# A two-layer hybrid diffusion step on one core: decay tables made in the projection, modulation pieces behind the heads, shorter attention units, merges that begin with the gate chunk

## The chip, the cores and the metric

The kernel runs on one core of one Trainium2 chip, in float32. The metric is device time in microseconds (us) of one execution. The inputs lie in HBM; all state between stages stays on the chip.

## The reference

Two trunk layers with the same shape run on 128 context tokens and 256 latent tokens, so on three tiles of 128 tokens. What matters here is one layer's token mixing:

```python
mod = jax.nn.silu(cond) @ lw['w_mod'] + lw['b_mod']
h = rmsnorm(x, lw['norm1']) * (1 + sc1) + sh1
proj = h @ lw['w_in']
# A: retention, 4 heads, decays from log_sigmoid(ret_decay), forward and backward
a = einsum('bhqd,bhkd->bhqk', qc, kc) * intra        # intra = exp(log_gamma * distance)
o = einsum('bhqk,bhkv->bhqv', a, vc) + einsum('bhqd,bhdv->bhqv', qc, s) * q_dec
o_ret = rmsnorm(or_f + flip(or_b), lw['ret_norm']) * jax.nn.silu(r_g)
# B: differential attention, 8 heads, two softmax halves
p = jax.nn.softmax(s, axis=-1)
wts = p[:, :, 0] - lam * p[:, :, 1]
# C: gated delta rule (not touched by the change)
merged = einsum('blnw,nwd->blnd', branches, lw['w_branch'])
m = sum(sigmoid(m_g) * merged, axis=2) @ lw['w_out']
```

After it come a second norm, a product-key expert layer over 16384 experts, and for both groups a last norm.

## The kernel before

A layer is a row of stages, each a block of five instruction streams (SP for transfers, TensorE or PE, ScalarE or ACT, VectorE or DVE, GpSimd or POOL) with a barrier behind it. There are no queues that reorder: what stands in the code is the order on the engine, and semaphores tie the engines together. The stages of a layer are `stage_mod`, `stage_norm`, then for each of the three branches a projection, the mixer and a `stage_merge`, then `stage_out`, a norm and `stage_experts`. A loop runs them for both layers.

**Products in split form.** Every product of a projection or merge is float32 in three parts: high times high, high times low, low times high. Weights come in chunks of 1024 x 512, in four quarters. For each of the chunk's eight tiles ACT writes the high part (`act_high`, one of four buffers), POOL subtracts to get the low part, and PE runs nine matmuls of 512 columns. `act_split` walks the chunks: it splits tiles 4 to 7 of this chunk and 0 to 3 of the next, then calls `use`, which takes the finished banks. `pe_project` is the loop on PE.

**stage_project** writes a branch's projection and rotates queries and keys on DVE (`rope`) beside the later chunks. For retention it has a part of four chunks (queries, keys, values) and a part of two chunks (gates, through Silu).

**stage_retention** transposes queries and keys, then on DVE waits for all loads, computes the logarithms of the decays (`log1p_parts`), weights the gates and adds three of eight modulation pieces. ACT makes the decay tables with 16 exponentials of 128 columns and 8 short ones. Then four heads follow: PE multiplies, ACT copies three blocks (`L742` to `L744`), DVE adds the scaled state parts (`L806`). A modulation piece (`pe_mod`, `dve_mod`) is a 256-column slice of the adaLN vector for the layer's later stages: eight matmuls on PE, then four additions on DVE out of the same bank, so piece after piece. One stands in each head, one behind the last; then the states and the store of the states, which ends the stage.

**stage_diff** has 24 units (3 tiles of 8 heads). In each, PE makes two score blocks (128 columns in the first tile, 384 in the others), DVE takes the maxima, ACT the exponentials with their sums, DVE combines the two halves into weights, PE turns the weights and multiplies them with the values, DVE copies the result out. Every third unit carries a modulation piece.

**stage_merge** turns the branch output (24 transposes, six banks; ACT and DVE split each bank into high and low) and then runs four chunks: gate, branch, gate, branch.

Of the kernel before, what the change touches and what calls it, by code (L numbers as in the profile page):

```python
# [11 lines left out]
ALU = mybir.AluOpType  # L12
# [133 lines left out]
def build(nc, I, O, debug=None):  # L146
    ctx = ExitStack()
    with ctx:
# [118 lines left out]
        def act_split(act, s, base, chunks, use, more=False, loop=True):  # L267
# [75 lines left out]
        def pe_transpose_tokens(pe, src, ready, turned):  # L343

            for t in range(TILES):
                pe.wait_ge(ready, t + 1)
# [12 lines left out]
        def act_turned_high(act, dst, s, full=False):  # L359
            for n in range(2 * TILES):  # L360
# [5 lines left out]
                nc.scalar.activation(features_view(dst, n), PS[n].rearrange("p (k n) -> p k n", k=4), ACT.Copy)\  # L366
                    .then_inc(s["turned_high"], 1)

        def dve_turned_low(dve, high, low, s, banks=range(2 * TILES)):
            for n in banks:  # L370
                dve.wait_ge(s["turned_high"], n + 1)
                nc.vector.tensor_tensor(features_view(low, n), PS[n].rearrange("p (k n) -> p k n", k=4),
                                        features_view(high, n).bitcast(F32), ALU.subtract).then_inc(s["turned_low"], 1)
# [193 lines left out]
        def stage_project(l, parts, turn):  # L567
# [3 lines left out]
            s = signals(STREAM + "banks_free done chain")  # L571
# [4 lines left out]
            with nc.Block(no_gpsimd_drain=True) as block:  # L576
                @block.sync
                def _(sp):
                    base = 0
# [11 lines left out]
                def _(act):  # L591
                    act.sem_inc(s["banks_free"], 2)
                    base = 0
                    for _, chunks, dst, func in parts:
                        def use(i, j):
                            for t in range(TILES):
# [5 lines left out]
                        base += chunks  # L602

# [5 lines left out]
                def _(dve):  # L609
                    clear_last_stage(dve, s)  # L610
                    c = Chain(dve, s["chain"])
                    for part in range(2):

                        dve.wait_ge(s["banks_free"], 2 + (part + 1) * turn_chunks // 2)
                        rope(dve, c, lambda t: PRJ[:, t, part * half:(part + 1) * half], table, groups, dim, TMP)

# [64 lines left out]
        def stage_retention(l):  # L681
            s = signals(MOD_SIGNALS + "loads chain squares mean root lgin lgexp lg tables transposed copied scores masked"
# [3 lines left out]
            DT = UP[:, 3072:4608].rearrange("p (h a n) -> p h a n", h=R_HEADS, a=3)  # L686
            AT = UP[:, 4608:5888].rearrange("p (b n) -> p b n", b=2)
            E2 = UP[:, 5888:6400].rearrange("p (h n) -> p h n", h=R_HEADS)
# [5 lines left out]
            LG, LZ, LS, LT = SM[:, 0:8], SM[:, 8:16], SM[:, 16:24], SM[:, 24:32]  # L694
            DEC = SM[:, 32:80].rearrange("p (g n) -> p g n", g=8)
# [3 lines left out]
            with nc.Block(no_gpsimd_drain=True) as block:  # L699
                @block.sync  # L700
                def _(sp):
                    sp.dma_start(LG, I["ret_decay"][l].rearrange("d h -> (d h)").partition_broadcast(P))\
# [1770 lines left out]
```

## Time and profile before

| what | value |
|---|---|
| median of 3 runs | 4626.7 us (4624.5 to 4637.73) |
| profiled execution | 4621.84 us, span 4620.0 us |
| PE busy | 3935.6 us, 85% |
| DVE busy | 2747.9 us, 59% |
| ACT busy | 1552.8 us, 34% |
| POOL busy | 1693.3 us, 37% |
| modulation pieces, issue to landing | 5.2 us median, 1024 KB each |

Busy shares are means over stages with different limits; they say which engine works most and not what an edit is worth. Matmuls are pipelined, so PE's 85% is not a share of its peak.

### The profile page before, as it was taken

The numbers are of one execution on the slowest core, as the hardware profiler recorded it, in microseconds if no ns is written. First come the engines' busy times: TensorE is split into PE (matmuls) and PEld (weight loads), VectorE is DVE, ScalarE is ACT, GpSimd is POOL, SyncE is SP. The second block draws the span as 40 slices with busy tenths as digits, with TensorE's granted clock in tenths as the row PEclk, the third lists the DMA queues.
The fourth block names the chain that finished last, engine by engine and source line by source line (L and its number), as shares of the span: only waits on it lengthen the run. The fifth ranks groups of instructions, "written<-read, shape, count | busy, mean of one in ns | idle before, by whom it ended". The sixth has DMA issues, their size and how long they took to land. (4 is left out here: it accounts for less than half of the span.)

```text
span 4620.0 us, 62027 instructions
## 1 busy us (share of the span) xinstructions
PE 3935.6 (85%) x20616; PEld 3269.5 (71%) x20616; DVE 2747.9 (59%) x5936; ACT 1552.8 (34%) x3206; POOL 1693.3 (37%) x1392
## 2 busy tenths in 40 slices
PE   5788798787889979999867887987877899799998
PEld 3567487566688868888645665875666888688876
DVE  3212646564268976668932135565643688766698
ACT  2334433222331282224423344332223313722244
POOL 2245154333433303344432441533433333043453
PEclk7899798897989999999978998988888999999999
DMA  5333232001328829999753332310012388399997
GB/s 199 120 119 111 92 116 78 6 6 37 123 96 302 319 103 352 354 351 370 295 181 119 119 120 101 111 65 5 6 55 106 106 324 294 121 357 353 356 372 275
DMA packets 335078, 819.39 MB, mean 177 GB/s; under 512 B 29548, under 2 KB 109500, under 8 KB 332732
## 3 DMA queue, kind: packets, MB, share of 16 engines
q1 hardware_dynamic: 258772, 530.74, 32.5%
q0 software_dynamic: 73728, 268.47, 15.5%
q10 hardware_dynamic: 2304, 16.78, 0.9%
q8 instruction: 142, 2.33, 0.2%
q14 instruction: 132, 1.08, 0.1%
HBM read 791.15 MB, written 24.74 MB: 177 GB/s over the span
## 5 line engine op out<-in xcount | busy, mean ns | idle before, releaser
L293 POOL TENSOR_TENSOR weight_ring_low<-weight_ring,weights_high 128x512 fp32r<-128x512 f32 x608 | 800.6, 1321 | 1271.2 <-ACT weights_high L265 1270.6
L2065 PE MATMUL bank<-work,weight_ring 128*128 128x256 f32 x4096 | 905.1, 379 | 1.6 <-ACT gates_z L2165 1.6
L2065 PEld LDWEIGHTS bank<-work,weight_ring 128*128 128x128 f32 x4096 | 777.1, 190 | 111.3 <-issue 1.9
L265 ACT ACTIVATE weights_high<-weight_ring 128x512 fp32r<-128x512 f32 x608 | 378.7, 631 | 800.8 <-PE bank L318 547.7
L317 PE MATMUL bank<-weights_high,h_features_high 128*128 128x512 f32 x960 | 385.2, 401 | 52.0 <-POOL weight_ring_low L293 34.1
L2081 PE MATMUL bank<-expert_low,expert_gates_split 128*128 128x512 f32 x1024 | 401.2, 392 | 0.0
L318 PE MATMUL bank<-weights_high,h_features_low 128*128 128x512 f32 x960 | 380.7, 397 | 0.0
L321 PE MATMUL bank<-weight_ring_low,h_features_high 128*128 128x512 f32 x960 | 380.2, 396 | 0.0
L317 PEld LDWEIGHTS bank<-weights_high,h_features_high 128*128 128x128 f32 x960 | 184.7, 192 | 105.3 <-POOL weight_ring_low L293 60.4
L2337 DVE TENSOR_TENSOR expert_gates_split<-work,expert_gates_split 128x256 fp32r<-128x256 f32 x256 | 108.8, 425 | 244.9 <-ACT expert_gates_split L2151 240.5
L2143 ACT ACTIVATE expert_high<-weight_ring 128x1024 fp32r<-128x1024 f32 x128 | 134.5, 1052 | 352.9 <-DMA weight_ring<-in_peer_v_dram 343.9
L334 PE MATMUL bank<-h_features_high,weights_high 128*128 128x384 f32 x640 | 219.9, 344 | 20.3 <-POOL weight_ring_low L293 10.1
L2080 PE MATMUL bank<-expert_high,expert_gates_split 128*128 128x512 f32 x512 | 216.1, 422 | 19.8 <-DVE expert_low L2331 15.2
L2081 PEld LDWEIGHTS bank<-expert_low,expert_gates_split 128*128 128x128 f32 x1024 | 193.6, 189 | 36.1
L2080 PE MATMUL bank<-h_features_high,expert_gates_split 128*128 128x512 f32 x512 | 214.1, 418 | 5.3 <-DVE expert_gates_split L2337 5.3
L335 PE MATMUL bank<-h_features_low,weights_high 128*128 128x384 f32 x640 | 217.4, 340 | 0.0
L338 PE MATMUL bank<-h_features_high,weight_ring_low 128*128 128x384 f32 x640 | 217.3, 339 | 0.0
L321 PEld LDWEIGHTS bank<-weight_ring_low,h_features_high 128*128 128x128 f32 x960 | 184.3, 192 | 39.6
L318 PEld LDWEIGHTS bank<-weights_high,h_features_low 128*128 128x128 f32 x960 | 184.7, 192 | 37.7
L2143 ACT ACTIVATE h_features_high<-weight_ring 128x1024 fp32r<-128x1024 f32 x128 | 134.6, 1052 | 219.5 <-DMA weight_ring<-in_peer_v_dram 204.1
L2134 ACT ACTIVATE work<-bank 128x512 f32<-128x512 f32 x128 | 75.3, 588 | 389.7 <-PE bank L2065 389.7
L2082 PE MATMUL bank<-expert_high,expert_gates_split 128*128 128x512 f32 x512 | 201.5, 393 | 0.0
(405 smaller groups left out, 8267.7 us busy)
## 6 DMA issues: line engine op xcount, KB each, us to landing
weight_ring<-in_peer_u_columns_dram SPq DMA_DIRECT2D x256, 512.0 KB, 6.3
weight_ring<-in_peer_v_dram SPq DMA_DIRECT2D x256, 512.0 KB, 5.7
weight_ring<-in_w_in_dram SPq DMA_DIRECT2D x208, 512.0 KB, 5.3
weight_ring<-in_w_mod_dram SPq DMA_DIRECT2D x32, 1024.0 KB, 5.2
weight_ring<-in_w_branch_dram SPq DMA_DIRECT2D x48, 512.0 KB, 6.7
weight_ring<-in_w_mod_dram SPq DMA_DIRECT2D x32, 512.0 KB, 6.1
weight_ring<-in_peer_wq_dram SPq DMA_DIRECT2D x32, 512.0 KB, 5.8
merged<-gate_matrix_rest SPq DMA_DIRECT2D x32, 512.0 KB, 8.4
```

Source lines behind the costliest of these rows:

```text
L265: nc.scalar.activation(WH[:, k % HIGHS, :], RW[:, j, k, :], ACT.Copy).then_inc(s["high"], 1)
L293: ops.tensor_tensor(RWL[:, j, k, :], RW[:, j, k, :], WH[:, k % HIGHS, :].bitcast(F32), ALU.subtract)\
L317: nc.tensor.matmul(PS[3 * j + t], xh[:, k, rows], WH[:, k % HIGHS, :], start=(k == 0), stop=False)
L318: mm = nc.tensor.matmul(PS[3 * j + t], xl[:, k, rows], WH[:, k % HIGHS, :], start=False, stop=False)
L321: mm = nc.tensor.matmul(PS[3 * j + t], xh[:, k, rows], RWL[:, j, k, :], start=False, stop=(k == KT - 1))
L334: nc.tensor.matmul(out, WH[:, k % HIGHS, cols], HTH[:, k, :], start=(k == 0), stop=False)
L335: mm = nc.tensor.matmul(out, WH[:, k % HIGHS, cols], HTL[:, k, :], start=False, stop=False)
L338: mm = nc.tensor.matmul(out, RWL[:, j, k, cols], HTH[:, k, :], start=False, stop=(k == KT - 1))
L2065: mm = nc.tensor.matmul(PS[4 + p % 2][:, b * DENSE:(b + 1) * DENSE], UR[:, q % RB, k * P:(k + 1) * P], HTF[:, k, :], start=(k == 0), stop= ...
L2080: nc.tensor.matmul(out, wh, hi[:, cs], start=(n == 0), stop=False)
L2081: nc.tensor.matmul(out, wh, lo[:, cs], start=False, stop=False)
L2143: nc.scalar.activation(VHI[n % 4], UR[:, q % RB, :], ACT.Copy).then_inc(s["v_high"], 1)
```

## The change

Four edits are made together.

1. `stage_project` for retention gets the decays: SP loads them first, DVE computes the logarithms behind the rotation, ACT takes the first exponential between the two parts and makes the tables of two heads before each of the two gate chunks is taken out.
2. `stage_retention` loses that work. Its DVE begins with the table masks; no modulation piece stands before head 0 or inside a head: two stand behind head 1, two behind head 2, four behind head 3. Gate weighting comes after head 1's evacuation, the state keys after head 0's. The head mean and the head norm stand before the last two and before the last piece.
3. `stage_diff` folds the negative scale into the query copy, so that a minimum gives the bias directly and each half signals by itself. The first softmax half is no longer normalised before the sum; the output copy scales instead. Two VectorE operations of a unit are gone.
4. `stage_merge` writes its four products out, lets ACT split the first gate tiles before it evacuates the transposes, and turns the last of six banks only after the first gate product. `stage_out` and the merges no longer wait for a DVE signal before the first transposes.

```diff
-        def act_split(act, s, base, chunks, use, more=False, loop=True):
+        def act_split(act, s, base, chunks, use, more=False, loop=True, begun=lambda: None):
             if base == 0:
                 act_high(act, s, 0, 0, 0, range(HIGHS))
+            begun()
...
+        def dve_decays(dve, c, s):
+            dve.wait_ge(s["decays"], 16)
+            c.link(nc.vector.tensor_scalar(DECAY_LS, DECAY_L, -1.0, None, ALU.mult))
+            nc.vector.tensor_tensor(DECAY_LT, DECAY_L, DECAY_LS, ALU.min).then_inc(s["lgin"], 1)
+            dve.wait_ge(s["lgexp"], 1)
+            c.link(nc.vector.tensor_scalar(DECAY_L, DECAY_L, 0.0, None, ALU.min))
+            w1, w2, w3 = SM[:, 80:88], SM[:, 88:96], SM[:, 96:104]
+            log1p_parts(dve, c, DECAY_LZ, w1, w2, w3, None)
+            nc.vector.tensor_tensor(DECAY_L, DECAY_L, w3, ALU.subtract).then_inc(s["lg"], 1)
+        def act_decays(act, s, heads):
+            act.wait_ge(s["lg"], 1)
+            for h in heads:
+                f, b = DECAY_L[:, h:h + 1], DECAY_L[:, R_HEADS + h:R_HEADS + h + 1]
+                nc.scalar.activation(DECAY_T[:, h, 1, :], TRI[:, TRI_POS, :], ACT.Exp, scale=f)
...
+                for g in (h, R_HEADS + h):
+                    nc.scalar.activation(DECAY_P[:, g, :], POS[:, 0:6], ACT.Exp, scale=DECAY_L[:, g:g + 1])
...
                         def use(i, j):
+                            if decays and base:
+                                act_decays(act, s, range(2 * j, 2 * j + 2))
...
+                        if decays and base < total:
+                            act.wait_ge(s["lgin"], 1)
+                            nc.scalar.activation(DECAY_LZ, DECAY_LT, ACT.Exp).then_inc(s["lgexp"], 1)
...
+            pieces_after = ((), (0, 1), (2, 3), range(4, PIECES))
...
-                        dve_mod(dve, c, s, 3 + h, MP)
...
                         dve.sem_inc(s["evacuated"], 1)
+                        if h == 0:
+                            state_keys()
+                        if h == 1:
+                            weighted_gates()
+                        if h + 1 < R_HEADS:
+                            for m in pieces_after[h]:
+                                dve_mod(dve, c, s, m, MP)
+                    for m in pieces_after[-1]:
                         dve_mod(dve, c, s, m, MP)
+                        if m == PIECES - 3:
+                            dve_head_mean(dve, s, R_DV, COLS, range(TILES), TILES * R_HEADS)
+                        if m == PIECES - 2:
+                            dve_head_norm(dve, c, s, R_DV, COLS, lambda t, g: Z[:, t, g * R_DV:(g + 1) * R_DV], range(TILES), 0)
...
-                            c.mark(nc.vector.tensor_reduce(MX[:, u, p:p + 1], PS[4 + 2 * (u % 2) + p][:, 0:b - a], AX, ALU.max))
-                        c.sync()
-                        nc.vector.tensor_scalar(MX[:, u, :], MX[:, u, :], -scale, None, ALU.mult).then_inc(s["maxes"], 1)
+                            nc.vector.tensor_reduce(MX[:, u, p:p + 1], PS[4 + 2 * (u % 2) + p][:, 0:b - a], AX, ALU.min)\
+                                .then_inc(s["maxes"], 1)
...
-                        nc.vector.tensor_copy(H[:, t, h * P:(h + 1) * P], PS[2][:, 0:P]).then_inc(s["ocopy"], 1)
+                        nc.vector.tensor_scalar(H[:, t, h * P:(h + 1) * P], PS[2][:, 0:P], RR[:, u, 0:1], None, ALU.mult)\
+                            .then_inc(s["ocopy"], 1)
...
-                        c.link(nc.vector.tensor_scalar(pp[:, 1, 0:b - a], pp[:, 1, 0:b - a], SS[:, u, 1:2], None, ALU.mult))
...
+            turn_banks = (3, 4, 5, 6, 7, 6)
+            late = 2 * TILES - 1
...
+                    for n in range(late):
+                        turn(n)
+                    for i in range(chunks):
+                        product(i, 0, HTH, HTL)
+                        if i == 0:
+                            pe.wait_ge(s["turned_low"], 4)
+                            turn(late)
+                        product(i, 1, OTH, OTL)
...
+                    act_split(act, s, 0, 2 * chunks, use,
+                              begun=lambda: act_turned_high(act, OTH, s, tiles=range(late), banks=turn_banks))
```

How the order moves, at three places. First VectorE in the attention stage, one plain unit of 384 columns (the weights operation, then the reductions, the copy of the unit before and the small steps up to the next weights operation), before:

```order
L996 SCALAR_TENSOR_TENSOR weight_ring<-weight_ring,small 128x384
L975 TENSOR_REDUCE small<-bank 128x1 x2
L977 TENSOR_SCALAR small<-small 128x2
L982 COPY h_tokens<-bank 128x128
L990 RECIPROCAL small<-small 128x2
L991 TENSOR_TENSOR small<-small 128x1
L993 TENSOR_SCALAR weight_ring<-weight_ring,small 128x384
```

and with the change:

```order
L1021 SCALAR_TENSOR_TENSOR weight_ring<-weight_ring,small 128x384
L1000 TENSOR_REDUCE small<-bank 128x1 x2
L1006 TENSOR_SCALAR h_tokens<-bank,small 128x128
L1015 RECIPROCAL small<-small 128x2
L1016 SCALAR_TENSOR_TENSOR small<-small 128x1
```

Seven operations have become five: the negation of the maxima and the scaling of the second half are gone. Second, ScalarE from the start of a merge to its first sigmoids, before:

```order
L366 ACTIVATE branch_features_high<-bank 128x4x128 x6
L265 ACTIVATE weights_high<-weight_ring 128x512 x12
L1726 ACT_TABLE_LOAD
L1726 ACTIVATE work<-bank 128x512 x3
L265 ACTIVATE weights_high<-weight_ring 128x512 x16
```

and with the change:

```order
L265 ACTIVATE weights_high<-weight_ring 128x512 x4
L368 ACTIVATE branch_features_high<-bank 128x4x128 x5
L265 ACTIVATE weights_high<-weight_ring 128x512 x8
L368 ACTIVATE branch_features_high<-bank 128x4x128
L1785 ACT_TABLE_LOAD
L1785 ACTIVATE work<-bank 128x512 x3
```

The first four weight splits now stand ahead of five evacuations, and the sixth stands behind the gate chunk. Third, VectorE in retention with the change, from the evacuation of the last head (L822) to the end; L443 and L444 are the additions of one modulation piece, L711 the head norm:

```order
L822 SCALAR_TENSOR_TENSOR h_tokens<-bank,small,h_tokens 128x256 x4
L443 TENSOR_TENSOR gdn_states<-gdn_states,bank 2x256 x3
L444 TENSOR_TENSOR gdn_states<-gdn_states,bank 2x256
L443 TENSOR_TENSOR gdn_states<-gdn_states,bank 2x256 x3
L444 TENSOR_TENSOR gdn_states<-gdn_states,bank 2x256
L700 TENSOR_SCALAR small<-small 128x12
L443 TENSOR_TENSOR gdn_states<-gdn_states,bank 2x256 x3
L444 TENSOR_TENSOR gdn_states<-gdn_states,bank 2x256
L707 RECIPROCAL small<-small 128x12
L711 SCALAR_TENSOR_TENSOR h_tokens<-h_tokens,small,gates_z 128x256 x12
L443 TENSOR_TENSOR gdn_states<-gdn_states,bank 2x256 x3
L444 TENSOR_TENSOR gdn_states<-gdn_states,bank 2x256
```

Before, one piece stood behind the last evacuation (L806) and the norm was the last thing of all:

```order
L806 SCALAR_TENSOR_TENSOR h_tokens<-bank,small,h_tokens 128x256 x4
L441 TENSOR_TENSOR gdn_states<-gdn_states,bank 2x256 x3
L442 TENSOR_TENSOR gdn_states<-gdn_states,bank 2x256
L660 TENSOR_SCALAR small<-small 128x12
L667 RECIPROCAL small<-small 128x12
L671 SCALAR_TENSOR_TENSOR h_tokens<-h_tokens,small,gates_z 128x256 x12
```

Three more pieces have moved behind the last head, and the last of them behind the norm.

## Rows read from the trace of the kernel before

**Rows 1.** Window of one attention stage: length, busy of PE, PEld, DVE, ACT, POOL, then PEclk, DMA share, GB/s.
```profile
440.00:560.00 120.00, 78.07 (x481) 51.21 (x482) 81.43 (x261) 57.46 (x199) 4.14 (x4) 0.77 0.36 119
```

**Rows 2.** Timeline of the first retention projection: start, length, engine, line, operation.
```profile
157.43 0.49 PE L317 MATMUL bank<-weights_high,h_features_high 128*128 128x512 f32 x1 [0.34 <-issue]
...
160.58 0.63 ACT L265 ACTIVATE weights_high<-weight_ring 128x512 fp32r<-128x512 f32 x1 [0.16 <-issue]
```

**Rows 3.** Timeline of the first retention stage, PE, DVE and ACT.
```profile
183.95 0.17 DVE L760 TENSOR_SCALAR small<-small 128x8 f32<-128x8 f32 x1 [69.01 <-DMA weight_ring<-in_state_ret_dram]
...
189.00 3.35 DVE L770 TENSOR_TENSOR gates_z<-gates_z,small 128x3072 f32<-128x3072 f32 x1
...
193.80 1.61 ACT L729 ACTIVATE small<-positions,small 128x6 f32<-128x6 f32 x8
...
198.02 1.89 PE L430 MATMUL bank<-weight_ring,conditions 128*2 128x256 f32 x16 [1.97 <-DVE gdn_states L442]
...
210.71 0.69 PE L849 MATMUL bank<-work 128*128 128x256 f32 x2
...
215.95 1.79 DVE L806 SCALAR_TENSOR_TENSOR h_tokens<-bank,small,h_tokens 128x256 f32<-128x256 f32 x4 [3.55 <-ACT h_tokens L744]
...
217.85 0.70 PE L849 MATMUL bank<-work 128*128 128x256 f32 x2 [0.93 <-DVEq L810]
...
240.60 0.42 DVE L442 TENSOR_TENSOR gdn_states<-gdn_states,bank 2x256 f32<-2x256 f32 x1
...
242.33 4.84 DVE L671 SCALAR_TENSOR_TENSOR h_tokens<-h_tokens,small,gates_z 128x256 f32<-128x256 f32 x12
```

**Rows 4.** DMA issues, the first of the first merge stage: count, size, us to landing.
```profile
weight_ring<-in_w_in_dram SPq DMA_DIRECT2D x1, 512.0 KB, 3.8
```

**Rows 5.** Timeline of the first merge stage, then the start of the third.
```profile
252.51 5.37 PE L350 MATMUL bank<-triangles,h_tokens 128*128 128x128 f32 x24 [6.12 <-DVEq L224]
...
258.42 2.17 ACT L265 ACTIVATE weights_high<-weight_ring 128x512 fp32r<-128x512 f32 x4
...
260.43 0.50 PE L317 MATMUL bank<-weights_high,h_features_high 128*128 128x512 f32 x1 [2.55 <-POOL weight_ring_low L293]
...
261.49 0.63 PE L318 MATMUL bank<-weights_high,h_features_low 128*128 128x512 f32 x1
...
264.87 0.40 PE L317 MATMUL bank<-weights_high,h_features_high 128*128 128x512 f32 x1
...
265.11 0.40 PE L318 MATMUL bank<-weights_high,h_features_low 128*128 128x512 f32 x1
...
278.91 0.49 PE L317 MATMUL bank<-weights_high,branch_features_high 128*128 128x512 f32 x1 [0.24 <-issue]
...
296.22 0.49 PE L317 MATMUL bank<-weights_high,h_features_high 128*128 128x512 f32 x1 [0.70 <-issue]
...
1131.60 4.59 PE L350 MATMUL bank<-triangles,h_tokens 128*128 128x128 f32 x24 [9.46 <-DVEq L224]
...
1138.80 0.80 PE L317 MATMUL bank<-weights_high,h_features_high 128*128 128x512 f32 x1 [2.60 <-POOL weight_ring_low L293]
```

**Rows 6.** Timeline of VectorE in the first attention stage: a 128-column unit, then 384-column units.
```profile
468.23 0.28 DVE L993 TENSOR_SCALAR weight_ring<-weight_ring,small 128x128 f32<-128x128 f32 x1
...
513.16 0.62 DVE L996 SCALAR_TENSOR_TENSOR weight_ring<-weight_ring,small 128x384 f32<-128x384 f32 x1
...
517.65 0.62 DVE L996 SCALAR_TENSOR_TENSOR weight_ring<-weight_ring,small 128x384 f32<-128x384 f32 x1
...
518.19 1.02 DVE L975 TENSOR_REDUCE small<-bank 128x1 f32<-128x384 f32 x2
...
519.58 0.29 DVE L982 COPY h_tokens<-bank 128x128 f32<-128x128 f32 x1 [0.17 <-PE bank L1054]
...
520.17 0.42 DVE L993 TENSOR_SCALAR weight_ring<-weight_ring,small 128x384 f32<-128x384 f32 x1
...
520.63 0.62 DVE L996 SCALAR_TENSOR_TENSOR weight_ring<-weight_ring,small 128x384 f32<-128x384 f32 x1
```

More of the change, by code:

```diff
@@ L357, in build, with act_turned_high @@
         HTF = BIG[:, 0:KT * DEC_SEQ].rearrange("p (k n) -> p k n", k=KT)
-        def act_turned_high(act, dst, s, full=False):
-            for n in range(2 * TILES):
+        def act_turned_high(act, dst, s, full=False, tiles=range(2 * TILES), banks=range(2 * TILES)):
+            for n in tiles:
                 act.wait_ge(s["turned"], n + 1)
@@ L365, in act_turned_high, with dve_turned_low @@
                                          ACT.Copy)
-                nc.scalar.activation(features_view(dst, n), PS[n].rearrange("p (k n) -> p k n", k=4), ACT.Copy)\
+                nc.scalar.activation(features_view(dst, n), PS[banks[n]].rearrange("p (k n) -> p k n", k=4), ACT.Copy)\
                     .then_inc(s["turned_high"], 1)
-        def dve_turned_low(dve, high, low, s, banks=range(2 * TILES)):
-            for n in banks:
+        def dve_turned_low(dve, high, low, s, tiles=range(2 * TILES), banks=range(2 * TILES)):
+            for n in tiles:
                 dve.wait_ge(s["turned_high"], n + 1)
-                nc.vector.tensor_tensor(features_view(low, n), PS[n].rearrange("p (k n) -> p k n", k=4),
+                nc.vector.tensor_tensor(features_view(low, n), PS[banks[n]].rearrange("p (k n) -> p k n", k=4),
                                         features_view(high, n).bitcast(F32), ALU.subtract).then_inc(s["turned_low"], 1)
@@ L681, in stage_retention @@
         def stage_retention(l):
-            s = signals(MOD_SIGNALS + "loads chain squares mean root lgin lgexp lg tables transposed copied scores masked"
+            s = signals(MOD_SIGNALS + "loads chain squares mean root transposed copied scores masked"
                            " out intra evacuated kd states statecopy stored")
@@ L837, in _ @@
                     scores(0)
-                    for m in range(3):
-                        pe_mod(pe, s, m, MP)
+                    pe.wait_ge(s["loads"], 2 * 16)
                     for h in range(R_HEADS):
@@ L857, in _ @@
                         mm.then_inc(s["out"], 1)
-                    for m in range(3 + R_HEADS, PIECES):
-                        pe_mod(pe, s, m, MP)
+                        for m in pieces_after[h]:
+                            pe_mod(pe, s, m, MP)
                     pe.wait_ge(s["mod_added"], PIECES)
@@ L1682, in stage_merge @@
             s = signals(STREAM + "gate_banks_free branch_banks_free done"
-                        " turned turned_high turned_low ready gate used chain ahead small")
+                        " turned turned_high turned_low gate used chain ahead small")
             GT = BIG[:, 0:TILES * CHUNK].rearrange("p (t n) -> p t n", t=TILES)
@@ L1722, in use @@
                             return
+                        if i == 0:
+                            act_turned_high(act, OTH, s, tiles=(late,), banks=turn_banks)
                         act.wait_ge(s["used"], i + 1)
```

126 lines of the change are left out of this document (63 added, 63 removed).

## Prediction

> **What bounds the kernel now.** I read the windows by stage first, then the timeline of each stage that the edits touch, engine by engine, and last the time to landing of the transfers. No engine is the bound of the whole: the stages run one after another, each behind a barrier, so an edit is worth what it takes from the length of its own stage, twice, since both layers run the same stages. Other stages (experts, gated delta rule, norms) are untouched; I cost them at nothing. The reader should see three things.
>
> In the attention stage nobody is full, TensorE 78.07 us and VectorE 81.43 us of 120, at a mean granted clock of 0.77 [rows 1]. The end of each unit is set by a loop: VectorE writes the weights, TensorE turns them, TensorE finishes the unit before, VectorE copies it out and then does the small steps of the next unit.
>
> In a merge stage TensorE turns 24 blocks in 5.37 us at the start, then waits for the first split weight tile; its first product is at 260.43, 7.9 us after 252.51 [rows 5]. ScalarE starts splitting the gate chunk at 258.42, behind six evacuations, although the first quarter of that chunk lands 3.8 us after issue [rows 4], at about 256.3.
>
> In retention, VectorE waits for the state matrix until 183.95, works through the decay logarithms until 189.0, weights the gates until 192.3 and adds modulation pieces before head 0 starts at 210.71 [rows 3]. Heads then follow 7.14 us apart, the last piece is added at 241.0, and only then come the state products and the store that ends the stage. The final head norm (4.84 us from 242.33) lies beside those.
>
> **Attention.** The change drops the scaling of the second softmax half (0.42 us, 384 columns) from the loop; the small operation before it stays, with another form. The next weights operation then starts where the dropped one started, 520.17 instead of 520.63 [rows 6]: 0.46 us per unit. The wait for TensorE in front of the copy at 519.58 is not shortened, so nothing more of this cycle can be had: the dropped negation after the reductions (518.19 plus 1.05) ends in that wait. In units with 128 columns the same step is 0.28 plus a gap of 0.04, 0.32 us [rows 6]. One layer has 7 of these and 16 wide ones behind the first: 7 x 0.32 + 16 x 0.46 = 9.6 us; I add 0.4 for the units that carry a modulation piece, where the negation is on VectorE's own path (513.16 to 517.65 is 4.49 against 2.98 for a plain unit). 10.0 a layer, **20 us**. The copy that now scales and the minimum in place of the maximum I cost as their forms before. ScalarE and TensorE come next; ScalarE's 57.46 of 120 leaves room [rows 1]. Low bound 12 (TensorE due next wherever its clock is at half), high bound 24 (denser work keeps the clock up).
>
> **Merges.** The gate chunk's first split no longer stands behind the evacuations: ScalarE can start at about 256.4 instead of 258.42, and TensorE keeps its 2.0 us distance, so the first product comes at 258.4. That is 2.0 us. In the third merge TensorE had waited 7.2 us (1131.60 to 1138.80), so there it is 1.3 [rows 5]. Mean 1.65, six merges: 9.9. The five evacuations now lie behind four splits, 2.2 us, and before the fifth split; TensorE needs that one 8 us after its start, so they are hidden. The last four transposes move behind the gate product and cost 0.6 each time: -3.6. They need one evacuation and one subtraction before the branch product's last half, 8 us later: hidden. The loop around the products is written out; its return takes 0.70 us of issue where two products inside it are 0.24 apart [rows 5]: +0.45, six times 2.7. Last, the clock. After the 2.55 us wait TensorE ran at its lower level, 1.2 GHz, from 261.49 to 264.87, eight matmuls at 0.42 instead of 0.24: 1.5 us [rows 5]. With 20 transposes ending near 257.0 the wait is 1.4 us and this stretch may vanish. Between 0 and 9.0 for six merges I take two thirds, 6.0. Sum 9.9 - 3.6 + 2.7 + 6.0 = **15 us**; bounds 9 and 19.
>
> The transposes are the weak point of that last term. Rows first: in the third merge 24 of them took 4.59 us, in the first 5.37 [rows 5], so the clock rose while only transposes ran. The Trainium skill (TensorE: Matmul & The Clock Gate, Part 4: PE-mode transpose) says that the full clock does not engage for transposes, since they do not count as busy in the same way. By that rule the products would still begin at the lower level and the merges give 9; by the rows the level can rise before them. This trace speaks against the rule.
>
> **Retention.** Removed in front of head 0: decays, gates, three pieces, tables. Head 0 can start when the state matrix has landed, at about 183.4 (one issue fewer ahead). What follows is my chain, with steps from rows 3: scores and a cold start, 3 us (no row; I bound it at 1 to 4), head period 7.1, so head 1 starts at 193.5. From a head's start to its evacuation is 5.24 (210.71 to 215.95), evacuation and hand-over 1.9: 200.6. Weighting the gates 3.35: 204.0. Adding piece 0, 1.97 (TensorE's wait before piece 2 at 198.02): 206.0. Piece 1 on TensorE 1.89: 207.9. The next scores, about 2: head 2 at 210. Plus 5.24 and 1.9: 217.1; piece 2 added 219.1; piece 3 on TensorE, 1.5: head 3 at 220.6. Plus 7.1: 227.8; piece 4, 229.7; pieces 5 and 6, 3.4 to 3.86 each: 237; then the head norm, which now stands **before** the last piece: 5.1, 242.1; piece 7 added, **244**. Before it was 241.02. So the pieces gain nothing by standing behind the heads: in the old order five of them lay in the shadow of the heads or of nothing dearer, in the new one four follow the last head one by one, and the norm, once beside the state products, is in front of them. I take +2.8 a layer, **+5.6 us**; bounds -1 and +4 a layer (all pieces at full clock, or all at the lower level). The transfers of the pieces are no limit: each is requested when the piece two before it has been used and lands some 5 us later (median 5.2 on the page); by my chain the last is requested at about 232 and wanted at 242.
>
> **Projection.** The decays go there. 16 table rows and 8 short ones took from 189.1 to 195.4 in retention [rows 3], 6.3 us; half before each of the two gate evacuations. In front of the first, the fifth weight split starts at 160.58. TensorE wants its tile four tiles after 157.43, at 165.6 (36 matmuls at 0.227, the spacing of the 60 between 264.87 and 278.5 in rows 5), so the split may start 2.0 earlier, at 163.6 [rows 2]: slack 3.0 against 3.15 added. In front of the second ScalarE waits 6 us anyway. A table load and the small exponential stand one chunk earlier with 3 us of cover. VectorE's logarithm chain (5 us in rows 3) has a chunk of 16 us; if every step of it waited for GpSimd it would be 1.3 late. I take +0.3 a layer, **+0.6**; bounds 0 and 1.5.
>
> **Sum.** -20 - 15 + 5.6 + 0.6 = -28.8. The profiled execution took 4621.84 us (span 4620.0 and 1.84 around it); with the change 4593.0. The median of the runs is 4626.7, 4.9 above it, so 4597.9; I say **4598 us**. A difference under 0.3% (14 us) is about what a measurement of this kernel cannot tell from none.
>
> **Rivals.**
> - The low clock stretch stays in every merge (the rule above): 6 us less, 4604. For it: all three merges of a layer show it, and the transposes themselves begin at the lower level. Against: the wait shrinks from 2.55 to 1.4.
> - Retention's pieces find the clock at full level and the tail is shorter than my chain, -1 a layer: 4590. For it: in the heads' loop the waits of up to 2 us kept the level. Against: behind the heads waits of over 3 us stand between pieces.
> - Retention is worse, +7 a layer or more (piece, add, piece, add at the lower level, each head starting cold): 4606 or more. For: TensorE does little else there.
> - **Slower than before:** the clock in attention. If TensorE ran at 1.2 GHz through the stage, its 78.07 us at 0.77 would be 120 us, as long as the stage is now [rows 1], and hand-overs cannot all be filled; with half of today's 42 us of idle left the stage is 141 and not 110 long, +31 a layer to my forecast: 4660. It decides from a mean clock of about 0.6. For it: the stage has stretches at half level already. Against: the same matmuls in less time make TensorE denser, not thinner.
> - The attention step saves nothing because the loop closes over ScalarE's exponentials: 4618, no change. Against: ScalarE is under half busy.
>
> **How the numbers follow.** Chances: my forecast and what lies within 8 us of it 0.56; low stretch stays 0.14; retention better 0.09; retention worse 0.09; attention gives little 0.07; clock falls in attention 0.03; something not thought of 0.02. The range that holds 8 in 10 goes from the upper bounds of the gains (24 + 19, retention -2, 44 less, thinned to 48 with what I may have missed) to small gains with a bad retention (12 + 9 - 8 - 3, 10 less): 4579 to 4614. Faster by over 0.3% takes the first four cases nearly whole: 0.87. Within 0.3%: 0.09. Slower: 0.04.
>
> **What would show it.** Attention: plain units 2.5 us apart on VectorE; wrong if they stay at 2.9, with ScalarE or TensorE's turn as releaser. Merges: first product about 5.9 us after the first transpose, and 0.24 spacing at once; wrong if the split starts later than 4 us in or 0.42 shows. Retention: last piece added 69 us after the stage's start or later, norm in front of it; wrong if by 66. Projection: no new wait of TensorE over 0.5 us at its fifth tile. Wrong as a whole if the stages not named here change length by more than 5 us.

## The result and the profile after

The changed kernel takes 4613.5 us (median of 20 runs, 4601.3 to 4623.0) against 4627.4 for the kernel before (20 runs). The ratio is 0.9971, 95% interval 0.9963 to 0.9978: 0.29% or 14 us faster, just under half of the forecast gain of 28.8. The profiled execution has a span of 4604.6 us against 4620.0, 15.4 less. It is one of the quicker runs of each kernel: 4606.4 us against the median of 4613.5 here, 4621.8 against 4627.4 before.

Windows cut at each stage's first transfer of the first layer; columns as in [rows 1]. (The first line of before starts 0.34 us ahead of its stage's first transfer, which is at 68.09; from there the stage is 107.12 us long.) Before:

```profile
67.75:175.21 107.46, 101.45 (x433) 81.96 (x434) 14.70 (x16) 40.49 (x67) 63.19 (x48) 0.97 0.28 98
175.21:252.55 77.34, 41.85 (x265) 27.40 (x265) 39.87 (x110) 23.44 (x76) 0.00 (x0) 0.79 0.43 139
252.55:332.83 80.28, 73.41 (x312) 59.86 (x312) 7.92 (x12) 27.67 (x46) 41.09 (x32) 0.94 0.37 131
440.54:549.32 108.78, 69.83 (x449) 43.90 (x450) 77.28 (x255) 51.79 (x188) 0.00 (x0) 0.77 0.30 99
549.32:632.05 82.73, 73.35 (x313) 59.92 (x313) 13.16 (x18) 27.67 (x45) 41.03 (x32) 0.93 0.37 130
```

After:

```profile
67.75:176.03 108.28, 102.14 (x433) 82.29 (x434) 25.12 (x40) 50.54 (x95) 63.15 (x48) 0.97 0.29 97
176.03:259.52 83.49, 47.86 (x265) 32.02 (x266) 35.96 (x86) 15.65 (x50) 0.00 (x0) 0.75 0.40 128
259.52:337.62 78.10, 72.29 (x312) 58.89 (x312) 7.54 (x12) 27.24 (x46) 41.08 (x32) 0.96 0.38 135
445.27:542.57 97.30, 63.21 (x449) 40.01 (x450) 66.96 (x207) 51.44 (x188) 0.00 (x0) 0.84 0.34 111
542.57:623.09 80.52, 72.47 (x313) 59.11 (x313) 12.76 (x18) 27.24 (x45) 41.75 (x32) 0.95 0.39 134
```

In order: projection, retention, merge, attention, merge. Attention is 11.5 us shorter and these two merges 2.2 each; retention is 6.15 longer and the projection 1.2. The second layer repeats it: retention 77.2 to 83.9, attention 107.9 to 97.1.

**Attention, VectorE, two plain wide units** (compare [rows 6]):

```profile
517.09 0.62 DVE L1021 SCALAR_TENSOR_TENSOR weight_ring<-weight_ring,small 128x384 f32<-128x384 f32 x1
...
519.02 0.35 DVE L1006 TENSOR_SCALAR h_tokens<-bank,small 128x128 f32<-128x128 f32 x1 [0.38 <-PE bank L1079]
...
519.48 0.22 DVE L1016 SCALAR_TENSOR_TENSOR small<-small 128x1 f32<-128x1 f32 x1
519.74 0.62 DVE L1021 SCALAR_TENSOR_TENSOR weight_ring<-weight_ring,small 128x384 f32<-128x384 f32 x1
```

The weights operation comes every 2.65 us, 2.98 before. The large scaling is gone; the wait for TensorE in front of the copy grew from 0.17 to 0.38. Three wide units of the kernel before waited longer for TensorE, 0.93 to 2.27 us, and two of the three are 1.1 and 1.3 us shorter with the change. These two, before:

```profile
498.70 0.29 DVE L982 COPY h_tokens<-bank 128x128 f32<-128x128 f32 x1 [0.93 <-PE bank L1054]
...
533.96 0.29 DVE L982 COPY h_tokens<-bank 128x128 f32<-128x128 f32 x1 [2.27 <-PE bank L1054]
```

**Retention, TensorE and VectorE** (compare [rows 3]; L872 starts a head, L432 is a modulation piece, L443 and L444 add it, L798 weights the gates, L711 is the norm, L887 the state products):

```profile
184.51 1.06 PE L872 MATMUL bank<-work 128*128 128x256 f32 x2
...
193.07 0.70 PE L872 MATMUL bank<-work 128*128 128x256 f32 x2 [1.90 <-DVEq L826]
...
201.92 3.36 DVE L798 TENSOR_TENSOR gates_z<-gates_z,small 128x3072 f32<-128x3072 f32 x1
...
207.09 1.89 PE L432 MATMUL bank<-weight_ring,conditions 128*2 128x256 f32 x16 [7.21 <-DVE gdn_states L444]
...
221.89 1.19 PE L872 MATMUL bank<-work 128*128 128x256 f32 x2 [0.29 <-issue]
...
232.53 1.89 PE L432 MATMUL bank<-weight_ring,conditions 128*2 128x256 f32 x16 [3.94 <-DVE gdn_states L444]
...
240.27 4.84 DVE L711 SCALAR_TENSOR_TENSOR h_tokens<-h_tokens,small,gates_z 128x256 f32<-128x256 f32 x12
245.14 1.30 DVE L443 TENSOR_TENSOR gdn_states<-gdn_states,bank 2x256 f32<-2x256 f32 x3
...
246.96 6.41 PE L887 MATMUL bank<-work 128*128 128x256 f32 x16 [4.83 <-DVE gdn_states L444]
```

Head 0 starts 26 us earlier than before, and the last piece is still added 5.9 us later (246.9; 241.0 before), 5.1 of it inside the stage.

**First merge, TensorE** (compare [rows 5]):

```profile
259.45 3.94 PE L1739 MATMUL bank<-triangles,h_tokens 128*128 128x128 f32 x20 [6.08 <-PEq L737]
265.45 0.47 PE L1751 MATMUL bank<-weights_high,h_features_high 128*128 128x512 f32 x1 [2.06 <-POOL weight_ring_low L294]
...
266.31 0.63 PE L1751 MATMUL bank<-weights_high,h_features_high 128*128 128x512 f32 x1
266.74 0.63 PE L1752 MATMUL bank<-weights_high,h_features_low 128*128 128x512 f32 x1
```

The first product comes 6.0 us after the first transpose, 7.9 before. The spacing still widens to 0.43 us, from 266.3 to 269.3, and it does so in all six merges. The same start cut into the first 15 transposes, the last ones, the wait, and the stretch of widely spaced products (the granted clock is the third number from the end):

```profile
259.45:262.60 3.15, 3.15 (x15) 3.15 (x16) 0.00 (x0) 0.00 (x0) 0.00 (x0) 0.50 0.60 161
262.70:263.39 0.69, 0.69 (x6) 0.45 (x4) 0.00 (x0) 0.06 (x1) 0.00 (x0) 1.00 1.04 404
263.40:265.45 2.05, 0.00 (x0) 0.03 (x1) 0.00 (x0) 1.88 (x4) 1.41 (x2) 1.00 1.06 395
266.35:269.30 2.95, 2.95 (x9) 2.27 (x8) 2.95 (x5) 2.44 (x5) 2.69 (x3) 0.50 1.05 390
```

The clock rises from 0.50 to 1.00 while TensorE does nothing but transposes, and falls again some products after the wait.

### The profile page after: what moved, and what is told of

It reads as the page before. It is cut to its first block and busy times, and to the rows that moved or that the text cites. A ratio compares the mean times of both kernels' runs of the same rounds, so it can differ in the third digit from the quotient of the medians.

```text
span 4604.6 us, 61727 instructions
## 1 busy us (share of the span) xinstructions
PE 3931.2 (85%) x20616; PEld 3268.2 (71%) x20616; DVE 2736.9 (59%) x5840; ACT 1555.3 (34%) x3210; POOL 1699.4 (37%) x1392
## 5 line engine op out<-in xcount | busy, mean ns | idle before, releaser
L318 PE MATMUL bank<-weights_high,h_features_high 128*128 128x512 f32 x672 | 268.9, 400 | 32.4 <-POOL weight_ring_low L294 18.9
L319 PE MATMUL bank<-weights_high,h_features_low 128*128 128x512 f32 x672 | 265.2, 395 | 0.0
L322 PE MATMUL bank<-weight_ring_low,h_features_high 128*128 128x512 f32 x672 | 264.9, 394 | 0.0
L2138 PE MATMUL bank<-h_features_high,expert_gates_split 128*128 128x512 f32 x512 | 214.2, 418 | 4.5 <-DVE expert_gates_split L2395 4.5
L2140 PE MATMUL bank<-h_features_high,expert_gates_split 128*128 128x512 f32 x512 | 199.9, 390 | 0.0
L1215 DVE SCALAR_TENSOR_TENSOR work<-bank,work 128x125 f32<-128x125 f32 (+2 forms) x576 | 188.0, 409 | 0.0
L318 PEld LDWEIGHTS bank<-weights_high,h_features_high 128*128 128x128 f32 x672 | 128.4, 191 | 70.4 <-POOL weight_ring_low L294 36.0
```

Of the source, the lines that this page charges most:

```text
L318: nc.tensor.matmul(PS[3 * j + t], xh[:, k, rows], WH[:, k % HIGHS, :], start=(k == 0), stop=False)
L319: mm = nc.tensor.matmul(PS[3 * j + t], xl[:, k, rows], WH[:, k % HIGHS, :], start=False, stop=False)
L322: mm = nc.tensor.matmul(PS[3 * j + t], xh[:, k, rows], RWL[:, j, k, :], start=False, stop=(k == KT - 1))
L2138: nc.tensor.matmul(out, wh, hi[:, cs], start=(n == 0), stop=False)
L2140: mm = nc.tensor.matmul(out, wl, hi[:, cs], start=False, stop=(n == N_KEYS - 1))
```

## The experiments

Each ran against the kernel before, whose own median was 4624.5 to 4628.2 us beside them; so the ratios are compared and not the medians. "Retention" is the first layer's stage in the profile, from its first transfer to that of the merge; second layer in brackets. These lengths vary from one execution to the next: the retention code of the changed kernel stands in the profiles of "changed", e2, e7 and e8, and its eight layers take 80.6 to 86.0 us.

| kernel | median us | ratio to before, 95% interval | retention us |
|---|---|---|---|
| before | 4627.4 | 1 | 77.3 (77.2) |
| changed | 4613.5 | 0.9971 (0.9963 to 0.9978) | 83.5 (83.9) |
| e1 without retention edits | 4591.0 | 0.9931 (0.9918 to 0.9944) | 77.6 (77.2) |
| e2 retention edits alone | 4635.3 | 1.0022 (1.0013 to 1.0032) | 82.8 (83.3) |
| e3 norm last | 4596.4 | 0.9938 (0.9926 to 0.9951) | 77.5 (80.7) |
| e4 pieces where they were | 4576.4 | 0.9893 (0.9878 to 0.9907) | 69.6 (70.3) |
| e5 two pieces a head | 4582.6 | 0.9902 (0.9887 to 0.9917) | 73.3 (69.9) |
| e6 and states early | 4572.8 | 0.9881 (0.9865 to 0.9897) | 62.4 (63.3) |
| e7 changed, spare products | 4606.1 | 0.9946 (0.9928 to 0.9963) | 83.5 (86.0) |
| e8 changed, spare transposes | 4605.5 | 0.9952 (0.9936 to 0.9968) | 80.6 (84.2) |
| e9 attention edit alone | 4606.9 | 0.9958 (0.9942 to 0.9974) | 77.1 (77.6) |
| e10 e6 and two banks | 4545.4 | 0.9822 (0.9806 to 0.9838) | 50.5 (53.0) |
| e11 e10 and spare products | 4550.6 | 0.9830 (0.9813 to 0.9847) | 50.3 (53.3) |

**e1, e2, e9: one part at a time.** e1 is the changed kernel with `stage_retention` and `stage_project` of the kernel before; e2 is the kernel before with these two changed, e9 with `stage_diff` changed.

```diff
 # e1
-            stage_project(l, [...], (2, ROPR, R_HEADS, R_DK), True)
+            stage_project(l, [...], (2, ROPR, R_HEADS, R_DK))
```

> The changed kernel with retention and its projection written as before (decays made in the retention stage, pieces in and around the heads); attention, merges and output stage stay as changed. Theory: the stages add up, retention and its projection cost 15.4 us in the two traces (2 x 6.4 and 2 x 1.2), so this runs at 4613 - 15 = 4598 us, ratio to before 0.9937. Rival: the loss in retention is only a shift that the next stages give back (a colder or warmer start of the merge), then it stays within 5 us of the changed kernel, 4608 to 4613.

> The kernel before with only the two retention edits (decays in the projection, pieces behind the heads, norm ahead of the last piece). Theory: retention 6.4 us longer and projection 1.2 us longer in each layer, 4627 + 15 = 4642 us, ratio 1.0033. Rival, the size of the forecast: 6 us, 4633, ratio 1.0013.

> The kernel before with the attention edit alone. Theory: the stage loses 11.5 and 10.8 us as in the changed kernel's trace, 22.3 in all, 4627 - 22 = 4604.5 us, ratio 0.9952; what the merges bring is then the rest between this and the run without the retention edits. Rival: part of these 22 us came from the stage's place behind a changed merge (other clock at its start); then 16 to 19 us, 4609.

By the ratios e1 is 0.40% (18 us) faster than the changed kernel and e2 0.22% (10 us) slower than before: the retention edits cost 10 to 18 us; their spans say 15.4 and 7.7. e1, which has the other two groups of edits, gains 0.69% (32 us) on the kernel before, where the forecast had 35. Part of e2's loss was given back, as e1's rival had it: its retention is 5.4 and 6.1 us longer, while the old merge behind it turns its 24 blocks in 4.31 us and not 5.37, and merge and projection together are 1.8 and 1.7 us shorter. Attention alone is 97.3 and 97.0 us long, as in the changed kernel, and gives 0.42% (19 us); the median fits the rival's 16 to 19 us, and the expected 22 (0.9952) lies inside the interval. The rival's reason is not the one: the stage itself lost 11.5 and 10.9 us.

**e3: the norm.**

```diff
-                        if m == PIECES - 3:
-                            dve_head_mean(...)
-                        if m == PIECES - 2:
-                            dve_head_norm(...)
+                    dve_head_mean(...)
+                    dve_head_norm(...)
```

> The changed kernel with the head's mean and norm back behind the last modulation piece. Theory: the norm's 5.1 us stand between piece 6 and piece 7 on the path that ends the stage, and behind it they lie beside the state products: last piece added about 5 us earlier, 9 to 10 us less in all, 4603.5 us, ratio to before 0.9949. The state products may also find the clock higher, 1 us a layer more: 4601.5. Rival: the piece's weights or the cold clock set the distance of the last pieces, and under 2 us come of it, 4611.

The time fell by 0.33% (15 us), where 9 to 10 were expected; in the traces retention lost 6.0 and 3.2 us, 9.2 in all, and the span 10.7. With the norm last the first layer's stage is back at its old length, 77.45 us against 77.34, and the second layer's is not: 80.7 against 77.2.

**e4: the places.** Three pieces ahead of head 0, one in each head, one behind; the norm is last as in e3, and state keys and gate weighting stand ahead of the pieces again.

```diff
-            pieces_after = ((), (0, 1), (2, 3), range(4, PIECES))
+                    for m in range(3):
+                        dve_mod(dve, c, s, m, MP)
                     mask(0)
                     for h in range(R_HEADS):
...
+                        dve_mod(dve, c, s, 3 + h, MP)
```

> The changed kernel with the pieces where they were (three ahead of head 0, one in each head, the last behind them), norm last; the decays stay in the projection. Theory: the decays' move is a gain by itself and the new place of the pieces is the whole loss. Pieces 0 to 2 then end on TensorE at about 196.5 (first weights land 187, steps of 3.86) and head 0 starts there and not 210.7; from head 0 to the last piece 30.3 us as before: 227 and not 246.9. Retention 63.5 us and not 83.5, 40 us less in all: 4573 us, ratio 0.9883. Rival: the transfers of the pieces' weights bound the stage, 8 of them 5.9 us apart on average, and it is no shorter than in the kernel before: 77 us a layer, 4600.

It is 0.78% (36 us) faster than the changed kernel. Retention is 69.6 us: 7.7 under before (6.9 in the second layer), so the decays' move is a gain by itself. It is 13.9 us under the changed kernel: 6.0 of that is the norm's place (e3), and the other 7.9, from e3's 77.5 to 69.6, are the places of the pieces, the keys and the gates (3.2 and 10.4 in the second layer). Norm and places together lose the gain of the decays about twice over. I expected 63.5; I had left out what stands between piece 2 and head 0, a mask, head 1's scores and piece 3, both at the lower level, and head 0 starts at 203.98 and not 196.5.

**e5, e6, e10: where a piece should stand.** e5 puts piece 0 behind head 0, one ahead of and one behind the products of heads 1 to 3, piece 7 last; keys and gates are weighted by the end of head 0, and the norm is last. e6 also puts the state products ahead of piece 7, on other banks, and the store of the states ahead of the other store; VectorE's norm stands ahead of the additions of piece 7 again, which the state products no longer wait for. e10 is e6 with a bank of their own for odd pieces (`two` is 1 there), for which the state products move to banks 4 to 7.

```diff
 # e5
+            pieces_in, pieces_after = ((), (1,), (3,), (5,)), ((0,), (2,), (4,), (6, 7))
...
 # e6, TensorE, behind head 3 and piece 6
-                    pe.wait_ge(s["mod_added"], PIECES)
+                    pe.wait_ge(s["intra"], R_HEADS)
                     pe.wait_ge(s["kd"], 1)
                     for g in range(8):
...
+                    pe_mod(pe, s, PIECES - 1, MP)
...
 # e10
-            MP = lambda j: PS[3][32 * j:32 * j + 2, 0:PIECE]
+            MP = tuple(lambda j, b=b: PS[b][32 * j:32 * j + 2, 0:PIECE] for b in (3, 2))
...
-            if m:
-                pe.wait_ge(s["mod_added"], m)
+            if m > two:
+                pe.wait_ge(s["mod_added"], m - two)
```

> The changed kernel with the pieces spread through the heads that already start at the ninth microsecond: piece 0 behind head 0, one ahead of and one behind the products of heads 1 to 3, the last behind head 3; gates weighted while head 0 runs, the norm last. Theory (a piece costs its 3 to 4 us only where nothing else lies beside it): heads 9.8 us apart, last piece added 52 us after the stage's start, retention 63.5 us and not 83.5 (changed kernel) or 69.6 (the run with the old places): 4564 us, ratio to before 0.987. Rival: TensorE finds its clock low after each wait, heads 12 us apart, and it is no better than the run with the old places, 4576.

> The run with two pieces a head, and the state products ahead of the last piece, on banks 2, 4, 5 and 6 so that they need not wait for bank 3; the store of the states ahead of the store of the modulation. Theory: the 7.2 us of state products and copies, which stood behind the last piece, go beside it and the norm: stage about 5 us shorter again, 58.5 us, 4554 us. Rival: the norm and the last piece behind it (5.1 and 1.9 us on VectorE) take the place of the state products as the end: no more than 2 us a layer, 4560.

> The run with the state products early, and the pieces in two banks in turn (3 and 2), so that TensorE need not wait for VectorE's additions of the piece before. Theory: its waits of 2.4 us ahead of pieces 1 and 3 and of 3.9 us ahead of piece 5, with the low clock behind them, are gone: heads 8 to 9 us apart and not 10.6, 11.1 and 11.5, retention 7 us a layer shorter, 4558 us, ratio 0.985. Rival: the weights of the pieces (two buffers, each landing some 5 us after its request) take the place of the additions, 3 us a layer at most, 4567.

e5 fell to its rival: heads 12.8, 13.2 and 11.7 us apart, and no better than e4. e6 took 10.9 and 6.6 us from e5's retention, more than the 5 expected, and ended at 62.4 and not 58.5 because it started from a longer stage; its time fell by only 0.21% (10 us), and in its profile the stretch of the last section, which no edit touches, is 6.9 and 2.1 us longer. TensorE around head 3 of e6 (L432 piece, L874 head):

```profile
214.15 1.88 PE L432 MATMUL bank<-weight_ring,conditions 128*2 128x256 f32 x16 [3.94 <-DVE gdn_states L444]
216.17 1.22 PE L874 MATMUL bank<-work 128*128 128x256 f32 x2
...
223.47 3.69 PE L889 MATMUL bank<-work 128*128 128x256 f32 x16 [0.29 <-ACT h_tokens L768]
```

And of e10 (L435 piece, L879 head):

```profile
205.84 1.04 PE L435 MATMUL bank<-weight_ring,conditions 128*2 128x256 f32 x16 [0.39 <-DMA weight_ring<-in_w_mod_dram]
207.44 0.70 PE L879 MATMUL bank<-work 128*128 128x256 f32 x2 [0.56 <-DVEq L837]
```

With one bank TensorE waits 3.94 us for the additions, and what follows this wait runs at the lower level: the piece takes 1.88 us and not 1.04. With two banks the wait is 0.39 us, for the weights, and heads are 7.8, 8.1 and 7.1 us apart. The stage's granted clock rises from 0.75 to 0.95:

```profile
176.48:226.94 50.46, 36.11 (x265) 25.12 (x266) 35.86 (x86) 15.21 (x50) 0.00 (x0) 0.95 0.65 212
```

The state products take 3.69 us in e6 and stood at 6.41 in the changed kernel. e10 is 82 us faster than the kernel before, the best here; retention gained more than the 7 us a layer that I expected of the second bank (12.0 and 10.4).

**e7, e8, e11: the clock in the merges.** Spare work goes into TensorE's 2 us wait, in bank 0, which the first product overwrites:

```diff
                     for n in range(late):
                         turn(n)
+                    pe.wait_ge(s["gate_banks_free"], 1)
+                    for _ in range(10):
+                        nc.tensor.matmul(PS[0][:, 0:TOK], HTH[:, 0, 0:P], HTH[:, 0, :], start=True, stop=True)
```

> The changed kernel, and in each merge ten spare products (128x384, overwritten afterwards in bank 0) fill TensorE's 2 us wait behind the 20 transposes. Theory A (only the wait lowers the clock): the stretch at 1.2 GHz in the first products vanishes, 1.5 us a merge, 9 us in all, 4604 us. Theory B (the transposes and the barrier ahead count too, the level is set by what stood before the stage): the stretch stays, within 3 us of the changed kernel, 4613, since the spare products end before the first weight tile is ready.

> As the run with spare products, with ten spare transposes in their place. Theory A (transposes keep the clock as products do): the same time as with spare products, 4604 us if those gain. Theory C (transposes do not keep the clock, only products do): stretch as in the changed kernel, 4613 us, while the spare products gain. If neither kernel gains, both fall.

> The run with two banks, and ten spare products in the wait at the start of each merge. Theory: the gain of 1.3 us a merge seen with the spare products alone adds: 8 us less than the run with two banks, ratio to before about 0.983. Rival: the clock takes it back in other stages (gated delta rule), less than 3 us.

TensorE of e7 and of e8 at the start of the first merge:

```profile
263.48 2.00 PE L1764 MATMUL bank<-h_features_high 128*128 128x384 f32 x10
265.78 0.47 PE L1751 MATMUL bank<-weights_high,h_features_high 128*128 128x512 f32 x1 [0.30 <-POOL weight_ring_low L294]
...
267.25 0.39 PE L1751 MATMUL bank<-weights_high,h_features_high 128*128 128x512 f32 x1
```

```profile
260.78 1.26 PE L1764 MATMUL bank<-triangles,h_tokens 128*128 128x128 f32 x10
263.16 0.47 PE L1751 MATMUL bank<-weights_high,h_features_high 128*128 128x512 f32 x1 [1.13 <-POOL weight_ring_low L294]
...
263.94 0.39 PE L1751 MATMUL bank<-weights_high,h_features_high 128*128 128x512 f32 x1
```

The stretch at 0.43 us is gone in all twelve merges of the two kernels, and in all six of e11. Transposes did as much as products. So work in the wait keeps the clock up, as Theory A had it for both kernels; but an idle wait is not enough for the stretch. Seven kernels have the new merges and no spare work (changed, e1, e3 to e6, e10), 42 merges: 34 of them wait 1.80 us or more, and all 34 show the stretch; of the other eight, with waits of 1.50 to 1.79, three show it and five do not. The first merge of e10 is one of the five:

```profile
226.88 4.50 PE L1747 MATMUL bank<-triangles,h_tokens 128*128 128x128 f32 x20 [9.30 <-PEq L743]
233.02 0.47 PE L1759 MATMUL bank<-weights_high,h_features_high 128*128 128x512 f32 x1 [1.64 <-POOL weight_ring_low L294]
...
234.48 0.40 PE L1759 MATMUL bank<-weights_high,h_features_high 128*128 128x512 f32 x1
```

And the fifth merge of e8 still has a wait of 1.95 us behind its spare transposes, and no stretch. So something besides the wait counts too; which, no run here shows.

By ratio e7 gains 0.25% and e8 0.19% on the changed kernel (11 and 9 us). The intervals touch its own, so this gain is at the edge of the noise. In the traces the first merge with the projection behind it is 2.4 to 2.7 us shorter; attention is 2.1 to 2.5 us longer in three of the four layers, and 1.4 shorter in the fourth. On top of e10 the same edit brings nothing (0.9830 against 0.9822), where 8 us were expected. Its trace shows where they went: the products of the six merges take 8.1 us less, but in four merges the first weights come later and the first product with them (6.7 to 7.2 us behind the first transpose, against 6.0), which costs 4.0, and attention is 0.7 and 2.3 us longer. Why the weights come later stays open.

## Why the prediction was wrong

| term | forecast us | in the two traces, both layers |
|---|---|---|
| attention | -20 | -22.3 |
| merges | -15 | -9.9 |
| retention | +5.6 | +12.8 |
| projection | +0.6 | +2.5 |
| stages not named | 0 | +1.5 (the rest to the span's -15.4) |

**Attention: the mechanism was right, the size in part luck.** A plain wide unit shrank by 0.33 us and not 0.46, because the wait for TensorE ahead of the copy grew by 0.2. The wide units with a piece gave 0.53 each (4.49 to 3.96), about as forecast. The rest came from where I had put nothing: three of the wide units, 2.81, 3.74 and 3.94 us long in the kernel before, the last two with waits of 0.93 and 2.27 us for TensorE, now take 1.90, 2.64 and 2.64, 3.3 us together, and the stage's start and end are 0.6 and 0.7 us shorter. The clock rose from 0.77 to 0.84; the rival with a falling clock was wrong. (Its 120 us were the window of [rows 1]; the stage itself is 108.8 long, with 69.83 of TensorE in it.)

**Retention: the step that failed.** The term was +2.8 us a layer, with +4 as its upper bound, and it measured +6.15 and +6.7: mis-sized by 3.6. All eight layers with this code, 80.6 us and up, lie above the forecast 80.1. The order of events is the one forecast, norm ahead of piece 7 included, and e3 confirms that term: 6.0 and 3.2 us against my 5.1. What I priced too low is the tail at the lower clock. Counted from the stage's first transposes, head 3 should start at 45.5 us and did at 45.95; piece 4 should be added at 54.6 and was at 56.4, since head 3 ran at 1.2 GHz more than half its way (6.8 us from start to evacuation, not 5.24); the last piece at 68.9, was 71.0, each piece 3.86 and none 3.4. Then the state products, which I had left at their old 6.1 us including the copies, took 7.2, also at the lower clock. My chain used a warm row for a stage in which every step waits for the one before. Of my cases the rival of +7 us a layer (0.09) came nearest, by its own mechanism. e10, with the waits between the pieces gone, has the same products at a clock of 0.95.

**Merges: the clock term failed too.** The start gained 1.92, 1.90, 1.15, 1.64, 0.96 and 0.93 us, mean 1.42 (forecast 1.65; with the 2.0 and 1.3 of [rows 5] in four and two merges the forecast should itself have been 1.77). The loop and the last four transposes, together a loss of 0.9 in my terms, came out as a gain of 1.4. The 6.0 us for a vanished low stretch did not come at all: 40 products spaced 0.40 to 0.43 us before, 42 after. Here the rival with a chance of 0.14 was true in its outcome, though not in its reason. The Trainium skill (TensorE: Matmul & The Clock Gate, Part 4: PE-mode transpose) says that the full clock does not engage for transposes. For the float32 transposes of this kernel the measurement decides against that rule. In all six merges of the changed kernel the distance between transposes falls from 0.21 to 0.11 us behind the 16th or 17th of them, and e8's spare transposes removed the stretch in six merges out of six. The stretch came back some products behind a wait of 2 us, where I had hoped for 1.4; spare work in this wait took it away in 18 merges of 18, and without any it was missing in five of the eight merges that waited 1.50 to 1.79 us.

**Projection: no wait, as forecast, but a colder start.** No new wait of TensorE stands at the fifth tile. From the first product to the stage's end the profiles give 104.9 us with 5 products spaced 0.40 us or more at the start (e2, with the decays, and e9, without) and 106.3 with 12 (e4, with); e1, without the decays, has 105.8 with 10. From before to the changed kernel this part grew by 0.7 and 0.9 us, with 2 and 4 more such products at 0.2 each: most of it is this clock. From the first transfer to the first product it grew by 0.4 in both layers, with one more transfer issued in front.

**The range** of 4579 to 4614 held the time, at its edge; the chances did not: at 0.29% the gain lies just inside what I counted as no change, to which I gave 0.09. The two ends do not follow from the sums given for them: 44 and 10 us less than 4626.7 are 4583 and 4617. Of the 13.4 us that are missing between the forecast -28.8 and the spans' -15.4, retention has 7.2, the merges 5.1, the projection 1.9 and the stages not named 1.5, and attention gave 2.3 more than its term.

## What to carry to other kernels

Place small dependent steps inside longer work that runs anyway, and check whether the hand-over between the two engines has a second bank. Here both were needed: spreading the pieces through the heads with one bank (e5) was no better than the old places (e4), and with two banks and the state products early retention went from 83.5 to 50.5 us with the same operations. TensorE's own busy time fell from 47.86 to 36.11 us with it, at a clock of 0.95 and not 0.75. Put nothing long ahead of a step that others wait for (e3). Where a chain is made of short waits, price its TensorE steps at the lower level, 1.9 us for a piece and not 1.04, unless the row you take them from has the same waits around it.

## What the runs showed of the hardware that I had not expected

The stretch from the start of the second merge to that of the third, with the gated delta rule, comes in two lengths, with the same operations. Of the 20 layers with the new merges 11 take 579.6 to 580.8 us (580.4 in both of the changed kernel), eight 586.1 to 587.3 (587.0 and 586.9 in e10), and one of e6 582.4. With the old merges it is 582.3 to 583.2 in five layers and 587.0 in one of e9. The difference arises within about 75 us of it; windows that start at the same place in the changed kernel and in e10 (in the same 80 us e10 gets through less work, 624 matmuls and not 685):

```profile
862.00:942.00 80.00, 68.28 (x685) 55.89 (x686) 47.49 (x127) 21.27 (x48) 39.24 (x49) 1.00 0.05 14
```

```profile
828.00:908.00 80.00, 68.87 (x624) 55.47 (x624) 45.47 (x116) 18.47 (x36) 36.35 (x44) 0.91 0.05 14
```

The granted clock is 1.00 in one and 0.91 in the other. What decides between them stays open: no run here isolates it. It is 6.6 us a layer, larger than most terms of my sum, and so a sum made from one profiled execution can be off by that much against a median. It may be what parts the changed kernel's profiled run, with the short length in both layers, from its median 7 us above it; the other runs have no profile that would show it.
